# VectorE's order at the end of an attention group: the mask of the pair's second unit ahead of the group's sums

**Trace summary.** One profiled execution on the slowest core, in us unless ns is written; L12 is line 12 of the kernel. 1 busy time (PEld: TensorE's weight loads), 2 busy tenths in 40 slices (PEclk: granted clock), 3 DMA queues, 4 the chain that ended last, 5 costly groups with the idle time before them and its releaser, 6 DMA issues.

```text
span 1571.1 us, 28170 instructions; the slowest of 8 cores (1562.0 to 1571.1 us)
## 1 busy us (share of the span) xinstructions
PE 1512.7 (96%) x10414; PEld 763.7 (49%) x10572; DVE 633.1 (40%) x875; ACT 643.8 (41%) x959; POOL 282.5 (18%) x184
## 2 busy tenths in 40 slices
PE   2999999999999999999999999999999899999999
PEld 0444444444444444555555544444555555555444
DVE  1413244234231233343333262000588788883234
ACT  2542532542522444112222356431677777782000
POOL 1003422421400000334322300010122222211000
PEclk9999999999999999999999999999999999999999
DMA  9791343244157010433443336870476789986797
GB/s 251 135 228 42 127 148 112 76 134 134 61 93 142 28 41 28 88 65 67 87 97 73 82 81 161 161 162 0 124 166 138 211 235 268 242 258 174 210 285 255
DMA packets 203699, 214.74 MB, mean 137 GB/s; under 512 B 113584, under 2 KB 171440, under 8 KB 198064
## 3 DMA queue, kind: packets, MB, share of 16 engines
q1 hardware_dynamic: 180128, 158.94, 33.7%
q0 software_dynamic: 15664, 39.85, 16.7%
q10 hardware_dynamic: 7776, 14.16, 2.9%
HBM read 189.78 MB, written 62.98 MB: 161 GB/s over the span
## 4 chain that ended last, share of the span: by engine, by line
PE 89%; DMA 5%; ACT 2%; DVE 2%; issue 2%; SPq 0%; ACTq 0%; DVEq 0%
PE PP L680 14%; PE PP L464 14%; PE PP L444 14%; PE PP L717 12%; PE PP L478 7%; PE PP L1261 5%; PE PP L1116 5%; PE PP L1018 4%; PE PP L1077 3%; PE PP L1006 3%; PE PP L1255 2%; DMA out<-otv 2%; DMA y_s<-sw 2%; DMA xp<-xT 1%; PE PP L698 1%
## 5 line engine op out<-in xcount | busy, mean ns | idle before, releaser
L444 PE MATMUL PP<-hT,wk 128*128 128x512 bf16 x1004 | 233.2, 383 | 7.8 <-DVE hT L427 6.8
L680 PE MATMUL PP<-hT,ring 128*128 128x416 bf16 x1280 | 229.3, 339 | 0.1
L1152 ACT ACTIVATE pt<-PP 128x1024 bf16<-128x1024 f32 x192 | 194.8, 1022 | 70.0 <-PE PP L1077 69.4
L464 PE MATMUL PP<-wv,hT 128*128 128x512 bf16 x1003 | 222.2, 379 | 1.1
L717 PE MATMUL PP<-hT,ring 128*128 128x512 bf16 x1003 | 220.4, 379 | 1.1
L1204 DVE TENSOR_TENSOR pt<-pt,masks 128x1024 bf16<-128x1024 bf16 x192 | 132.9, 710 | 185.6 <-ACT pt L1152 184.7
L680 PEld LDWEIGHTS PP<-hT,ring 128*128 128x128 bf16 x1280 | 125.1, 98 | 100.9
L444 PEld LDWEIGHTS PP<-hT,wk 128*128 128x128 bf16 x1024 | 100.7, 99 | 131.9 <-issue 13.6
L464 PEld LDWEIGHTS PP<-wv,hT 128*128 128x128 bf16 x1024 | 100.1, 98 | 122.9 <-issue 3.4
L717 PEld LDWEIGHTS PP<-hT,ring 128*128 128x128 bf16 x1024 | 100.2, 98 | 120.8
L842 DVE SCALAR_TENSOR_TENSOR u<-th,PP 128x416 bf16<-128x416 f32 (+3 forms) x64 | 79.2, 1379 | 153.8 <-PE PP L680 150.6
(11 more groups left out here) (91 smaller groups left out, 1572.5 us busy)
## 6 DMA issues: line engine op xcount, KB each, us to landing
xp<-xT SPq DMA_DIRECT2D x28, 1024.0 KB, 11.6
ring<-wsm POOLq DMA_DIRECT2D x32, 512.0 KB, 7.4
out<-otv SPq DMA_DIRECT2D x64, 256.0 KB, 5.2
xr<-xres SPq DMA_DIRECT2D x48, 256.0 KB, 5.8
part_s<-otv SPq DMA_DIRECT2D x48, 256.0 KB, 6.0
kT_s<-kTo SPq DMA_DIRECT2D x16, 512.0 KB, 2.9
v_s<-vst SPq DMA_DIRECT2D x32, 256.0 KB, 3.6
kT<-kT_s SPq DMA_DIRECT2D x8, 1024.0 KB, 10.2
```

The costliest lines, as they stand in the source:

```text
L444: m = e.matmul(bank(KB[hp % 4]), lhsT=wk[hp][:, c, :], rhs=hT[:, c, (k % 4) * 512:(k % 4) * 512 + 512], start=(c == 0), stop=(c == 15))
L464: m = e.matmul(bank(6 + cb), lhsT=hT[:, c, t0:t0 + 128], rhs=wv[cb][:, c, :], start=(c == 0), stop=(c == 15))
L680: m = e.matmul(bank(b + n % 2)[:, 0:CH], lhsT=w[:, ck, :], rhs=hT[:, ck, CH * k:CH * k + CH], start=(ck == 0), stop=(ck == 15))
L1152: e.activation(out=pt[n % 4][:], in_=PP[n % 2][:], func=AF.Exp, scale=0.125).then_inc(*T.up("exp", n))
```

**Old kernel.**

| what | value |
|---|---|
| time, two runs | 1576.8 and 1835.46 us |
| time of the profiled execution | 1572.68 us |
| its span, slowest core | 1571.1 us |
| cores, first to last instruction | 1562.0 to 1571.1 us |
| TensorE busy | 1512.7 us (96%) |
| VectorE busy, ScalarE busy | 633.1 us (40%), 643.8 us (41%) |
| attention, 1310 to 1420 us: TensorE, VectorE, ScalarE busy | 105.82, 91.90, 88.21 of 110 us |

**Task.**

```python
for window, dilation in ((128, 1), (512, 4), (2048, 16)):
    scores = einsum(q, k) * dh ** -0.5        # banded: keys 0..window behind, by stride
    p = exp(scores - m); l = sum(p)
    o = einsum(p, v) / l;  lse = m + log(l)
w = softmax(stack(lses))                      # mixture of the three patterns
y_b = (sum over patterns of w * o) * silu(b_gate)
y = x + concat(y_a, y_b) @ w_out
```

**Patch.** In VectorE's loop over pairs the mask of unit 2p-1 is issued before the sums of the group that unit 2p-3 closes; the sums then stand between the two masks of an iteration. Nothing else is touched, and no operation is added or removed.

```diff
     def dve_attn(e):
         for p in range(NP + 6):
             n = 2 * p - 3
+            if 0 < p <= NP:
+                dve_mask(e, 2 * p - 1)
             if 0 < n < NIT and closes(n):
                 dve_sums(e, n)
-            if 0 < p <= NP:
-                dve_mask(e, 2 * p - 1)
             if p < NP:
                 dve_mask(e, 2 * p)
```

**Effect.** Slower: a run takes 1.1% more time than it did.

The kernel after took 1592.67 us (median of 10 runs), the kernel before 1576.04 us (8 runs). The ratio over the undisturbed runs is 1.0114, 95% interval 1.0101 to 1.0127, which is 1576.04 x 0.0114 = 18.0 us slower. (The medians include a few disturbed runs, the ratio does not.) The profiled execution after took 1592.87 us.

What follows compares the result with a forecast made beforehand. The prediction took TensorE to bound the attention stage; losses of +15 us at group ends, less some 3 us that waits share, from about 1575 us gave 1587 us, 8 times in 10 between 1575 and 1601 us.

Steps and rivals of the forecast that it cites:

- An earlier mask has almost nothing to give: Attention stage: TensorE waited only 1.3 us for masks over its last 240 us, so masking unit 2p-1 earlier gains almost nothing.
- 22 ends with two sums, 0.42 us each, 9 us: Group ends with two sums and six fill matmuls per pair: TensorE starts near 1297.75 instead of 1297.33, 9 us lost overall.
- Copies, 5.6 us: Ends closed by one copy: four already waiting lose the whole mask, 2.6 us; some 16 others perhaps 0.2 us each, 3 us.
- Nothing at ends with eight fill matmuls: Group ends with eight fill matmuls: slack is some 0.4 us larger, so no loss is taken.
- Some 3 us that waits share: Deduction from the +15 us sum of losses: some 3 us that waits share.
- No idle time later to make this up: TensorE after the delayed group ends: it has no later idle time to recover the loss.
- The rival: VectorE's 0.42 us idle before the sums absorbs the mask; TensorE ends at 1574 us, no slower; no separate chance given.

Runs made afterwards that it cites:

- the new order with all inverses later: Kernel after, with Ln and Exp of every group's inverse moved on ScalarE behind the exp of unit 2p+1 and the copy: 1597.81 us, ratio 1.0146 to the kernel before.

**Why the prediction was right in direction and wrong in size.**

The forecast was 1587 us, 12 us slower than about 1575, in a range of 1575 to 1601 us; measured were 1592.67 us and 18.0 us by the ratio. Direction and bottleneck were right, the size was short by a third. The step that failed is the cost of one group end with two sums: 0.42 us at each of 22, with nothing for a wait of the mask on its exp. The runs showed 0.21 us where the exp came in time and 0.83 to 0.88 us where Ln and Exp stood ahead of it.

- **The main cause.** TensorE bounds the attention stage, and the first value product of a group waits until VectorE has read the finished group out of its two PSUM banks. The change puts the mask of unit 2p-1, and that mask's wait for its exp, ahead of this reading. Summed waits of TensorE for the two sums went from 0.1 to 15.8 us and for the copies from 2.9 to 6.9 us (means of the 8 cores), 19.7 us more, less 0.4 us for masks and 1.7 us at one wait for a fill's sum; the attention stage grew by 18.2 us and the stretches before and behind it by less than 1 us. The clock is no part of it: windows of 4 us with their granted clocks give an estimate of 1.1 us lost per core in the stage before and 0.4 us after. With the sums first again at the ends with two sums, and the mask first only at the copies, 2.4 us of the 18 were left.
- **"An earlier mask has almost nothing to give": right.** The waits for masks were 1.4 us before and 1.0 us after, in the mean of the cores.
- **22 ends with two sums, 0.42 us each, 9 us: the count held, the size failed, and this is the step that was wrong.** The slowest core shows such waits at 21 of the 22 ends, 14.9 us in sum. They are not all alike: 0.21 us at the first end of a head pair and 0.83 to 0.88 us at the three others (1.15 us at one of them). The forecast took a first end as the pattern for all. At the others the exp of unit 2p-1 stands behind the Ln and the Exp of an inverse on ScalarE (0.62 and 0.63 us), and ends some 0.55 us after the group is complete, while VectorE idles. The first end was itself overstated: the sums release TensorE after 0.15 us (with two of the inverses moved, sums from 1305.11 to 1306.39 and the product at 1306.54) and not after the 0.25 us taken from a copy, and a mask that starts at 1295.47 and takes 0.64 us ends at 1296.11 and not near 1296.2.
- **The shares, as far as runs show them.** With Ln and Exp of two of the four inverses in each head pair moved behind the exp, in both orders, the new order cost 8.0 us (roughly 5 to 11) and not 18.0; the waits for sums fell from 15.8 to 8.1 us. So about 10 us of the 18 hang on where those Ln and Exp stand. The fourth ends, at 0.88 us each, and the second copies, at 0.49 us, kept theirs ahead of the exp, so the whole share may be larger; that was not shown. The wait for the exp ahead of the sums, with the mask left behind them, cost 7.6 us alone. The mask's time at a punctual exp leaves 0.21 us an end. The parts do not simply add: what counts is how far the sums end beyond TensorE's slack. Another theory, that only the mask's own time counts, is out: with those inverses moved the mask still stood ahead of the sums when the waits at the second and third ends fell from some 0.84 to 0.21 us, and its own duration had fallen by just 0.21 (0.90 to 0.69 us) of those 0.63. The mask's time without any wait ahead of it was not run by itself.
- **Copies, 5.6 us: near, somewhat high, and not where they were looked for.** With the mask first at these ends alone the kernel was 2.4 us slower (interval -0.2 to 4.9), and the waits grew by 2.6 us; in the full change they grew by 4.0. The forecast spread a small loss over 20 ends; on the slowest core it fell on 9. Five are second copies of a head pair, some 0.5 us each, where Ln and Exp of the last inverse again stand ahead of the exp. Four are third copies, which had waited 0.74 us before: three now wait 1.2 us, one 0.73, where VectorE is behind and GpSimd copies keys.
- **"Nothing at ends with eight fill matmuls": right.** There was one wait of 0.25 us there on the slowest core.
- **"Some 3 us that waits share": about 2 us.** The waits for masks and one wait of a fill matmul shrank by 2.1 us. The latter, 2.4 us on the slowest core before, is missing in the forecast's list of what TensorE waited for.
- **"No idle time later to make this up": right.** From the last sums to the end it took 142.0 us before and 141.9 us after (means of the 8 cores).
- **The rival, that the mask fits into VectorE's idle time before the sums: wrong.** The idle time did move: VectorE's waits for exps rose from 184.7 to 223.8 us, and its waits ahead of the sums fell from 21.2 to 1.0 us. But idle time before an operation that others wait for is not free when what fills it ends later than the idle time did.

One cost was not in the forecast at all. The mask at the second to fourth end took 0.90 us, and 0.69 us at the first. At one second end it ran from 1311.04, while GpSimd multiplied the inverse by the gate from 1310.24 to 1311.39. With Ln and Exp moved, the mask started at 1304.50, ahead of GpSimd's operation at 1305.85, and took 0.69 us. The Trainium skill, "SBUF — State Buffer", section "Who interferes with whom", says that a VectorE instruction with two SBUF inputs contends with a GpSimd instruction that reads SBUF; the two durations agree with it.

The place of Ln and Exp has a price of its own in the old order too: moving all four inverses of a head pair there cost 13 us and moving two cost 5.4 us, where at most 2 were expected. Part of it was not traced.

**What to carry to other kernels.**

In an in-order queue, put what frees a buffer for the bottleneck engine ahead of what feeds it one step later, even when the latter could start sooner: one mask of 0.64 us and its wait cost TensorE 0.83 to 0.88 us at most of the ends with two sums here. Before pricing a reordering, look at when each moved wait is met at every kind of iteration (here first, middle and last group, and the copies) and not at one; what stands ahead of the producer on its own engine sets that time. And when an operation is moved out of the way to test a cause, make the same move in the kernel before as well: here it cost 13 and 5.4 us by itself.

**What the runs showed of the hardware.**

- VectorE's mask (two bf16 inputs in SBUF, 128x1024) took 0.69 us alone, 0.90 us when it began inside the last third of GpSimd's 1.15 us multiplication, and up to 1.16 us in the stretches where GpSimd copied keys (four copies in 3.3 us). The busy time of all masks rose from 132.9 to 141.6 us with the change, without an operation added.
- TensorE's granted clock was 0.57 from 1230 to 1238 us, behind a wait of 1.97 us, in the kernel after, and 0.60 from 1342 to 1346 us, behind one of 2.24 us, in the new order with all inverses later; in both cases part of the stretch ran at 1.2 GHz. Other cores waited 2.2 us without a fall, and some falls had no such wait right ahead of them.
- From the recorded end of VectorE's last read of PSUM to TensorE's waiting matmul 0.15 us passed behind the sums and 0.25 us behind the copies (1253.86 + 0.68 to 1254.79 us).
